# Two MoE layers: the experts' order as a matmul of one-hot places, and overflow counted before the first SwiGLU block

## The chip, the cores and the metric

The kernel runs on one core of one Trainium2 chip. The metric is device microseconds of one execution. Five engines work side by side, each in the order of its own program: TensorE (PE, matmuls), VectorE (DVE), ScalarE (ACT), GpSimd (POOL) and SyncE (SP, which here only issues transfers). They wait for one another by semaphores. Transfers run on 16 DMA engines.

## The reference, cut to what matters

Two decoder layers over 1024 tokens of width 1024. Each has a mixer (attention with a state space in layer 0, a convolution module in layer 1) and then a mixture of 32 experts: each token goes to two of them, and every expert is two matmuls around a SwiGLU.

```python
counts = jnp.bincount(eid, length=MOE_EXPERTS)      # eid: the expert of each of 2 * 1024 slots
...
def expert_block(args):
    xb, e = args
    gu = xb @ w_gate_up[e]                          # 1024 x (2 * 512)
    return (jax.nn.silu(gu[:, :EXPERT_FF]) * gu[:, EXPERT_FF:]) @ w_down[e]   # 512 x 1024
```

All is float32. The gate-up weights of one expert are 4096 KB and the down weights 2048 KB, so one layer reads 32 times 6 MB.

## The kernel before

`moe(k, layer)` is run twice. It has two stages.

**Routing.** PE turns the token tiles and forms the router's logits. DVE picks the group and the two experts of each token (one-hot table `M`), counts the tokens per expert and gives each token a rank in its expert. PE turns this into tables: which token stands in which row of which expert. The first three experts (`FIXED = 3`) keep their number as their place. The other 29 are sorted by their count, and arithmetic on the sorted position `nth` gives each its `place` in the order in which experts are computed (lines 1602 to 1611). `fold_sorted` (lines 1613 to 1615) is the one-hot of the places: row p has a one in the column of the place of expert p modulo 32.

From the places DVE then forms `order`, the list of expert numbers by place, in four steps on 32 x 32 tables of each partition: compare all places with all columns (line 1616), multiply by the expert's number (line 1619), sum over the last axis (line 1642) and cast to an integer (line 1643). Between these stand the row indices of the late experts (`row_index`, which needs the product at line 1438) and `yidx`, the indices by which results are written (lines 1622 to 1624, which need the products at line 1440).

**Experts.** For each place q the 128-row tokens are gathered by POOL (`gather`), turned on PE (line 1448), copied with a gain by DVE (`xT_evacuate`, line 1628) and then taken in blocks of 32 rows: gate and up on PE (line 1466), silu on ACT, the product and a transpose on DVE (`hidden`, lines 1635 and 1639), down on PE (line 1481), a copy on ACT, a scatter by POOL. An expert has 2 to 4 such blocks, 84 in a layer.

**The weights' stream.** SP issues all loads of weights in order. Those of the experts at places 0 to 2 do not depend on the routing, except the down weights of place 2. Gate-up weights have four buffers and down weights three. At place 3 SP waits for `order_ready`, reads the expert's number and loads its gate-up weights. It then waits for `over_ready` before it loads the down weights of place 2, since that buffer, `wd[2]`, holds the routing tables until then. From there on each load waits until PE has finished with the buffer's last user (`gu_done`, `d_done`).

**Overflow.** An expert with more tokens than its blocks hold sends the rest to a loop at the end. `count_overflow` finds how many tiles that takes, `place_overflow` gives them numbers, `index_overflow` computes the rows of the overflowing tokens (three steps on ranks, lines 1679 to 1681, then lines 1683 to 1685) and raises `over_ready`. In the order of DVE's program:

```python
            sort_weights()                       # sum and cast of order, then order_ready
            dve.wait_ge(turned, 1)
            xT_evacuate(0, CAP[0], xT_ready)     # PE's first gate-up block waits for this
            count_overflow()
            place_overflow()
            for n in range(NB):
                hidden(n)
                ...                              # the next expert's xT_evacuate
                if n == 0:
                    index_overflow()
```

Of the kernel before, what the change touches and what calls it, by code (L numbers as in the profile page):

```python
# [1033 lines left out]
def moe(k, layer):  # L1034
# [13 lines left out]
    with ExitStack() as ctx:  # L1048
# [18 lines left out]
        def early(shape):  # L1067
            n = math.prod(shape[1:])
            flat = tables[:, used[0]:used[0] + n]
            used[0] += n  # L1070
            assert used[0] <= KF * D, used
            return shaped(flat, shape)
# [57 lines left out]
        fold = behind[2]  # L1130
        wrap, hf = early([P, NE]), early([P, NE])
        empty_y, yf = part_of(acts, 512, [P, P // TB, NE]), part_of(acts, 640, [P, P // TB, NE])
        order_f = early([P, NE])
        cap_e, excess = early([P, NE]), early([P, NE])
        extra, incl, shift, oe = behind[3], behind[4], behind[5], sb("oe", [P, MAX_OVER])
        one_row = behind[6]
# [15 lines left out]
        both_ready, ranked, rows_ready, tabled = sem("both_ready"), sem("ranked"), sem("rows_ready"), sem("tabled")  # L1152
        tab_ready, spread, h_index, y_index, order_ready = sem("tab_ready"), sem("spread"), sem("h_index"), sem("y_index"), sem("order_ready")
        fold_ready, chosen, v_ready = sem("fold_ready"), sem("chosen"), sem("m_v_ready")
        over_ready, padded, table_made = sem("over_ready"), sem("padded"), k.dma_sems[layer]["table_made"]
        dve_link, pool_link = sem("m_dve_link"), sem("m_pool_link")
        gu_loaded = [k.dma_sems[layer]["gu_loaded0"]] + [sem(f"gu_loaded{p}_") for p in range(1, 4)]
# [150 lines left out]
        def _(pool):  # L1308
# [16 lines left out]
            link(pool.iota(slot_ids[:], [[T, 2], [1, NT]], base=0, channel_multiplier=NT))  # L1325
            link(pool.tensor_copy(eid[:], iota_i[:, 0:NE]))
            link(pool.tensor_copy(place[:, 0:FIXED], iota_i[:, 0:FIXED]))
            link(pool.iota(iota_i[:], [[TB // 2, 2], [TB, P // TB], [1, TB // 2]], base=0, channel_multiplier=0))
            link(pool.tensor_copy(pos_row[:], iota_i[:]))
            link(pool.tensor_copy(slot_next[:], slot_ids[:].rearrange("p j i -> p (j i)")))  # L1330
# [72 lines left out]
        def _(pe):  # L1403
# [31 lines left out]
            pe.matmul(ps[:, SPREAD, 0:FIXED], tabT[:], fold[:, 0:FIXED], start=True, stop=True).then_inc(spread, 1)  # L1435
            pe.wait_ge(tab_ready, 3)
            pe.wait_ge(fold_ready, 1)
            pe.matmul(ps[:, TOTALS, 0:NE], tabT[:], fold_sorted[:], start=True, stop=True).then_inc(spread, 1)
            for b in range(P // TB):
                mm = pe.matmul(ps[:, RANKS, b * NE:(b + 1) * NE], tabT_rows[:, b, :], fold_sorted[:], start=True, stop=True)  # L1440
# [75 lines left out]
        def _(dve):  # L1516
# [96 lines left out]
            link(tt(fold_sorted[:], fold[:], place[:], ALU.mult))  # L1613
            link(dve.tensor_reduce(place_col[:], fold_sorted[:], AX.X, ALU.add))
            ts(fold_sorted[:], eid[:], place_col[:, 0:1], None, ALU.is_equal).then_inc(fold_ready, 1)
            link(tt(cmp[:], eid[:, :].unsqueeze(2).to_broadcast([P, NE, NE]), place[:, :].unsqueeze(1).to_broadcast([P, NE, NE]), ALU.is_equal))  # L1616
            dve.wait_ge(spread, 2)
            row_index(ps[:, TOTALS, FIXED:NE], FIXED, NE)
            link(tt(cmp[:], cmp[:], eid[:, :].unsqueeze(1).to_broadcast([P, NE, NE]), ALU.mult))  # L1619
            dve.wait_ge(spread, 3)  # L1620
            rows = ps[:, RANKS, 0:P // TB * NE].rearrange("p (b e) -> p b e", e=NE)
            link(ts(empty_y[:], rows, 0.0, float(PAD), ALU.is_equal, ALU.mult))
# [10 lines left out]
            def hidden(n):  # L1633
# [3 lines left out]
                if n >= 2:  # L1637
                    dve.wait_ge(d_done, n - 1)
                dve.transpose(hhT[:, n % 2, :], hh[:, n % 2, :]).then_inc(hhT_ready, 1)

            def sort_weights():
                link(dve.tensor_reduce(order_f[:], cmp[:], AX.X, ALU.add))  # L1642
                dve.tensor_copy(order[:], order_f[:]).then_inc(order_ready, 1)

            def weigh_choices():
                dve.wait_ge(ex_out, 1)
# [21 lines left out]
            def place_overflow():  # L1668
                link(dve.tensor_tensor_scan(incl[:], one_row[:], extra[:], 0.0, ALU.mult, ALU.add))
                link(dve.tensor_copy(n_over[:], incl[:, NE - 1:NE]))  # L1670
                link(tt(cmp[:], incl[:].unsqueeze(1).to_broadcast([P, MAX_OVER, NE]), eid[:].unsqueeze(2).to_broadcast([P, MAX_OVER, NE]), ALU.is_le))
                link(dve.tensor_reduce(oe[:], cmp[:], AX.X, ALU.add))
                link(ts(oe[:], oe[:], float(NE - 1), None, ALU.min))
                link(dve.tensor_copy(over_expert[:], oe[:]))
                link(tt(shift[:], incl[:], extra[:], ALU.subtract))
                link(stt(out=shift[:], in0=shift[:], scalar=float(P), in1=cap_e[:], op0=ALU.mult, op1=ALU.subtract))

            def index_overflow():
                link(tt(E[:], rank[:].rearrange("p e i -> p i e"), in_tiles(cap_e[:], NE), ALU.is_lt))
                link(tt(W[:], rank[:].rearrange("p e i -> p i e"), in_tiles(shift[:], NE), ALU.add))  # L1680
                link(stt(out=W[:], in0=E[:], scalar=float(PAD), in1=W[:], op0=ALU.mult, op1=ALU.add))
                for j in range(2):
                    link(tt(Msel[:, j, :, :], M[:, j, :, :], W[:], ALU.mult))
                link(dve.tensor_reduce(posf[:], Msel_flat, AX.X, ALU.add))
                link(dve.tensor_copy(pos[:], posf[:]))
                dve.sem_inc(over_ready, 1)

            sort_weights()
            dve.wait_ge(turned, 1)
            xT_evacuate(0, CAP[0], xT_ready)  # L1690
            count_overflow()
            place_overflow()
            for n in range(NB):
                q, tl = blocks_of[n]
                hidden(n)
                if tl == 0 and q + 1 < NE:
                    dve.wait_ge(turned, q + 2)
                    xT_evacuate((q + 1) % 2, CAP[q + 1], xT_ready)
                if n == 0:
                    index_overflow()  # L1700
                if n == 3:
                    weigh_choices()
# [606 lines left out]
```

## Time and profile before

| | us |
|---|---|
| median of three runs | 2042.64 |
| lowest and highest of them | 2038.26, 2043.83 |
| the profiled execution, its own time | 2038.71 |
| span of its trace | 2037.0 |

| engine | busy us | share of the span |
|---|---|---|
| PE | 1861.3 | 91% |
| PE weight loads (beside the matmuls) | 1136.4 | 56% |
| DVE | 886.7 | 44% |
| ACT | 427.2 | 21% |
| POOL | 405.7 | 20% |

The busy time of PE is that of pipelined matmuls whose ends are modelled, so a busy PE is not one at its peak. The two expert stages lie at about 545 to 1035 and 1502 to 1998 us of the span; the routing of layer 0 lies at about 495 to 545 us. All times below are from the start of the span. PEclk in a row is the granted TensorE clock as a share of 2.4 GHz: 0.50 is 1.2 GHz.

### The profile page before, as it was taken

To read this page: it belongs to the slowest core of one execution; us is meant where nothing else is said; L and a number is where in the kernel's file an instruction comes from. 1 tells how busy PE (TensorE), PEld (TensorE's weight loads), DVE (VectorE), ACT (ScalarE), POOL (GpSimd) and SP (SyncE) were. 2 spreads that over 40 slices of the span, in tenths; PEclk is the share of its full clock that TensorE was granted. 3 is DMA by queue.
4 is the path that set the end of the run, shared out by engine and by line. 5 is a ranking of instruction groups with operands and counts; after the bars stand their busy time and mean duration, and the time that the engine had idled before them with its cause. 6 is when DMAs were issued, how large, how long until landed. Compare 5 with 4: busy or idle time off the path is not lost. (4 is left out here: it accounts for less than half of the span.)

```text
span 2037.0 us, 46991 instructions
## 1 busy us (share of the span) xinstructions
PE 1861.3 (91%) x20566; PEld 1136.4 (56%) x20566; DVE 886.7 (44%) x1980; ACT 427.2 (21%) x965; POOL 405.7 (20%) x524
## 2 busy tenths in 40 slices
PE   7999999999699999998959999799969999999892
PEld 5677766666466666555645444345546666655551
DVE  3666666564721111111135999893271121111114
ACT  2433332345011111100123122133401111101010
POOL 2211111012122222212123011120112222222210
PEclk9999999999699999999979999899979999999996
DMA  9300000044699999999987456413589999999997
GB/s 324 81 11 1 11 11 10 0 186 170 259 421 420 428 423 427 423 429 426 421 316 207 87 113 134 108 32 134 205 321 421 425 426 426 426 426 425 427 411 289
DMA packets 94256, 541.95 MB, mean 266 GB/s; under 512 B 23366, under 2 KB 46970, under 8 KB 76392
## 3 DMA queue, kind: packets, MB, share of 16 engines
q1 hardware_dynamic: 68376, 479.13, 57.5%
q0 software_dynamic: 23040, 51.43, 9.1%
q10 hardware_dynamic: 2640, 8.44, 1.0%
q8 instruction: 160, 2.62, 0.5%
q14 instruction: 40, 0.33, 0.1%
HBM read 504.29 MB, written 43.03 MB: 269 GB/s over the span
## 5 line engine op out<-in xcount | busy, mean ns | idle before, releaser
L1635 DVE TENSOR_TENSOR acts<-acts,ps 128x128 f32<-128x128 f32 x168 | 66.8, 397 | 681.8 <-ACT acts L1293 681.5
L1466 PE MATMUL ps<-wgu,xT 128*32 128x256 f32 x5376 | 312.1, 385 | 16.0 <-issue 16.0
L1354 POOL DMA_INDIRECT y_rows<-rows_in_out,yidx x168 | 166.7, 992 | 751.7 <-ACT rows_in_out L1287 741.7
L1466 PEld LDWEIGHTS ps<-wgu,xT 128*32 128x32 f32 x5376 | 174.5, 111 | 134.9 <-issue 29.1
L1481 PE MATMUL ps<-wd,acts 128*32 128x256 f32 x3520 | 209.9, 379 | 0.0
L1293 ACT ACTIVATE acts<-ps 128x128 f32<-128x128 f32 x168 | 46.6, 277 | 673.5 <-PE ps L1466 673.5
L1466 PE MATMUL ps<-x_res,xT 128*32 128x256 f32 x2816 | 163.7, 385 | 11.6 <-issue 11.6
L1466 PE MATMUL ps<-early_gu,xT 128*32 128x256 f32 x2560 | 152.0, 391 | 7.4 <-DVE xT L1628 4.1
L1481 PEld LDWEIGHTS ps<-wd,acts 128*32 128x32 f32 x3520 | 115.9, 110 | 74.0
L1466 PEld LDWEIGHTS ps<-x_res,xT 128*32 128x32 f32 x2816 | 92.9, 111 | 73.3 <-issue 18.6
L2231 DVE SCALAR_TENSOR_TENSOR conv<-dd,par,conv 128x256 f32<-128x256 f32 (+1 forms) x255 | 131.4, 591 | 0.2
L1466 PEld LDWEIGHTS ps<-early_gu,xT 128*32 128x32 f32 x2560 | 84.2, 113 | 66.3 <-issue 13.3
L865 PEld LDWEIGHTS ps<-m_hT,early_gu 128*128 128x128 f32 x1024 | 116.1, 192 | 4.7 <-issue 3.3
L865 PE MATMUL ps<-m_hT,early_gu 128*128 128x128 f32 x1024 | 116.9, 275 | 0.8 <-DMA early_gu<-in_w_in 0.8
L1858 PE MATMUL ps<-c_hT,early_wd 128*128 128x512 f32 x256 | 112.7, 593 | 3.5 <-ACT sig L2019 3.3
L1287 ACT ACTIVATE rows_in_out<-ps 128x256 f32<-128x256 f32 x168 | 64.4, 384 | 243.3 <-PE ps L1481 243.3
L1894 PE MATMUL ps<-w_pw,c_hT 128*128 128x512 f32 x256 | 112.4, 593 | 1.5 <-ACT c_hT L2036 1.5
L1866 PE MATMUL ps<-c_hT,early_wd 128*128 128x512 f32 x256 | 112.5, 592 | 0.0
L1481 PE MATMUL ps<-early_wd,acts 128*32 128x256 f32 x1856 | 110.9, 379 | 0.0
L1628 DVE TENSOR_TENSOR xT<-ps,g_exp 128x384 f32<-128x384 f32 (+2 forms) x128 | 59.0, 502 | 100.1 <-PE ps L1448 100.1
L919 PE MATMUL ps<-w_out_sb,m_yT 128*128 128x512 f32 x192 | 85.2, 596 | 0.0
L1858 PEld LDWEIGHTS ps<-c_hT,early_wd 128*128 128x128 f32 x256 | 48.4, 190 | 64.5 <-issue 64.1
(354 smaller groups left out, 2216.4 us busy)
## 6 DMA issues: line engine op xcount, KB each, us to landing
wgu<-in_moe_w_gate_up SPq DMA_DIRECT2D x32, 4096.0 KB, 30.0
wd<-in_moe_w_down SPq DMA_DIRECT2D x42, 2048.0 KB, 27.8
early_gu<-in_moe_w_gate_up SPq DMA_DIRECT2D x18, 4096.0 KB, 29.9
x_res<-in_moe_w_gate_up SPq DMA_DIRECT2D x14, 4096.0 KB, 25.7
early_wd<-in_moe_w_down SPq DMA_DIRECT2D x22, 2048.0 KB, 23.7
early_wd<-in_conv_w_pw SPq DMA_DIRECT2D x22, 512.0 KB, 5.5
conv<-prod POOLq DMA_DIRECT2D x20, 512.0 KB, 4.5
x_res<-x_park SPq DMA_DIRECT2D x2, 4096.0 KB, 39.4
```

What stands on the lines that cost most here:

```text
L865: mm = pe.matmul(ps[:, bank, (t % 4) * P:(t % 4 + 1) * P], w_x[:, j, t * P:(t + 1) * P], hT[:, j, :], start=(j == 0), stop=(j == KD - 1))
L919: mm = pe.matmul(ps[:, bank, :], attn_T[p][:, j, :] if j < 4 else yT[:, j, :], w_out[:, j, 512 * half:512 * half + 512], start=(j == 0), s ...
L1287: act.activation(y[:, n % YB, :], ps[:, Y + n % 2, 0:D // 4], ACT.Copy).then_inc(y_ready, 1)
L1354: pool.indirect_dma_start(out=y_quarters, out_offset=bass.IndirectOffsetOnAxis(ap=yidx[:, tl, q:q + 1], axis=0), in_=y[:, n % YB, :], in_o ...
L1466: mm = pe.matmul(ps[TB * g:TB * g + TB, GU + n % 2, 0:2 * P].rearrange("p (a f) -> p a f", a=2), xT[:, q % 2, j, TB * tl:TB * tl + TB], wg ...
L1481: mm = pe.matmul(ps[TB * g:TB * g + TB, Y + n % 2, 0:D // 4], hhT[:, n % 2, TB * j:TB * j + TB], wd[q % 3][:, j, D // 4 * g:D // 4 * g + D ...
L1628: tt(xT[:, p, 4 * half:4 * half + 4, 0:tokens], ps[:, TRN + half, :].rearrange("p (k t) -> p k t", k=4)[:, :, 0:tokens], g_exp[:, 4 * half ...
L1635: tt(hh[:, n % 2, :].rearrange("q (k f) -> q k f", k=KF), by_k(sg[:, n % 2, :]), by_k(ps[:, GU + n % 2, P:2 * P]), ALU.mult).then_inc(hh_r ...
L1858: mm = pe.matmul(ps[:, GATE, :], wg[:, p, j, :], hT[:, j, HALF * h:HALF * h + HALF], start=(j == 0), stop=(j == KD - 1))
L1866: mm = pe.matmul(ps[:, LIN + n % 2, :], wa[:, p, j, :], hT[:, j, HALF * h:HALF * h + HALF], start=(j == 0), stop=(j == KD - 1))
L1894: mm = pe.matmul(ps[:, BACK + half, :], yT[:, j, :], w_pw2[:, j, 512 * half:512 * half + 512], start=(j == 0), stop=(j == CT - 1))
L2231: ins = dve.scalar_tensor_tensor(out=out[s], in0=dd[:, s, q + k0:q + k1], scalar=par[:, c, 2 * q - 1 + s:2 * q + s], in1=out[s] if r else ...
```

## The change

Three edits, all in `moe`, so all are made once in each layer.

1. `order` is no longer formed on DVE from 32 x 32 tables. POOL makes a table `e_of_p` ahead of time (three more instructions): row p is p in all 32 columns for p under 32 and zero below. PE multiplies it with `fold_sorted`, ahead of the product that `row_index` needs, and every output row is then the list of experts by place. DVE waits for that product and copies 32 rows of it out of PSUM as integers. The steps at lines 1616, 1619, 1642 and 1643 go.
2. `count_overflow` stands ahead of the wait for `turned` and of the first `xT_evacuate`, where the two last steps of `order` stood.
3. The three steps on ranks leave `index_overflow` and become `shift_ranks`, called after `place_overflow`, so ahead of the first `hidden`.

```diff
@@ POOL, ahead of the routing
+            link(pool.iota(iota_i[:, 0:NE], [[0, NE]], base=0, channel_multiplier=1))
+            link(pool.tensor_copy(e_of_p[:], iota_i[:, 0:NE]))
+            link(pool.affine_select(out=e_of_p[:], in_=e_of_p[:], compare_op=ALU.is_ge, fill=0.0, base=NE - 1,
+                                    pattern=[[0, NE]], channel_multiplier=-1))
@@ PE
             pe.wait_ge(fold_ready, 1)
+            pe.matmul(ps[0:NE, TABLE, 2 * P:2 * P + NE], e_of_p[:], fold_sorted[:], start=True, stop=True).then_inc(order_spread, 1)
             pe.matmul(ps[:, TOTALS, 0:NE], tabT[:], fold_sorted[:], start=True, stop=True).then_inc(spread, 1)
@@ DVE
             ts(fold_sorted[:], eid[:], place_col[:, 0:1], None, ALU.is_equal).then_inc(fold_ready, 1)
-            link(tt(cmp[:], eid[:, :].unsqueeze(2).to_broadcast([P, NE, NE]), place[:, :].unsqueeze(1).to_broadcast([P, NE, NE]), ALU.is_equal))
+            dve.wait_ge(order_spread, 1)
+            dve.tensor_copy(order[0:NE, :], ps[0:NE, TABLE, 2 * P:2 * P + NE]).then_inc(order_ready, 1)
             dve.wait_ge(spread, 2)
             row_index(ps[:, TOTALS, FIXED:NE], FIXED, NE)
-            link(tt(cmp[:], cmp[:], eid[:, :].unsqueeze(1).to_broadcast([P, NE, NE]), ALU.mult))
             dve.wait_ge(spread, 3)
...
-            def sort_weights():
-                link(dve.tensor_reduce(order_f[:], cmp[:], AX.X, ALU.add))
-                dve.tensor_copy(order[:], order_f[:]).then_inc(order_ready, 1)
...
-            def index_overflow():
+            def shift_ranks():
                 link(tt(E[:], rank[:].rearrange("p e i -> p i e"), in_tiles(cap_e[:], NE), ALU.is_lt))
                 link(tt(W[:], rank[:].rearrange("p e i -> p i e"), in_tiles(shift[:], NE), ALU.add))
                 link(stt(out=W[:], in0=E[:], scalar=float(PAD), in1=W[:], op0=ALU.mult, op1=ALU.add))
+
+            def index_overflow():
                 for j in range(2):
...
-            sort_weights()
+            count_overflow()
             dve.wait_ge(turned, 1)
             xT_evacuate(0, CAP[0], xT_ready)
-            count_overflow()
             place_overflow()
+            shift_ranks()
```

The order of DVE's instructions in layer 0 before, from the end of the place arithmetic to the first steps after the first copy of tokens (`xT`). In these rows `wd` stands for the routing tables, which lie in that buffer, and `early_gu` for tables that lie behind the first expert's weights:

```order
L1616 TENSOR_TENSOR wd<-early_gu,wd 128x1024
L1590 TENSOR_SCALAR wd<-ps 128x29
...
L1619 TENSOR_TENSOR wd<-wd,early_gu 128x1024
L1622 TENSOR_SCALAR acts<-ps 128x128
L1623 SCALAR_TENSOR_TENSOR acts<-ps,acts 128x128
L1624 TENSOR_SCALAR yidx<-acts,quarter 128x128
L1642 TENSOR_REDUCE wd<-wd 128x32
L1643 CAST order<-wd 128x32
L1628 TENSOR_TENSOR xT<-ps,g_exp 128x4x96 x2
L1657 MEMSET wd 128x3
```

The same place of DVE's program now, where every line number behind the new lines is 6 higher at first and 4 higher at the end:

```order
L1623 CAST order<-ps 32x32
L1596 TENSOR_SCALAR wd<-ps 128x29
...
L1628 TENSOR_SCALAR acts<-ps 128x128
L1629 SCALAR_TENSOR_TENSOR acts<-ps,acts 128x128
L1630 TENSOR_SCALAR yidx<-acts,quarter 128x128
L1659 MEMSET wd 128x3
L1661 TENSOR_SCALAR wd<-wd 128x29
...
L1668 SCALAR_TENSOR_TENSOR early_gu<-wd,early_gu 128x32 x7
L1634 TENSOR_TENSOR xT<-ps,g_exp 128x4x96 x2
L1671 SCALAR_TENSOR_TENSOR early_gu<-early_gu 128x32
```

The cast of `order` now stands ahead of the row indices, the three 1024-element steps are gone, and the fourteen instructions of `count_overflow` (lines 1659 to 1668) stand between `yidx` and the first copy of tokens.

PE before, from the product that gives the first three experts' rows (128x3) to the first gate-up block (`early_gu,xT`):

```order
L1435 MATMUL ps<-early_gu,wd 128x3
L1438 MATMUL ps<-wd 128x32
L1440 MATMUL ps<-wd,rows_in_out 128x32 x4
L1448 MATMUL ps<-ident,rows_in_out 128x2x4x16 x8
L1466 MATMUL ps<-early_gu,xT 32x256 x32
```

And now:

```order
L1440 MATMUL ps<-early_gu,wd 128x3
L1443 MATMUL ps<-wd 32x32
L1444 MATMUL ps<-wd 128x32
L1446 MATMUL ps<-wd,rows_in_out 128x32 x4
L1454 MATMUL ps<-ident,rows_in_out 128x2x4x16 x8
L1472 MATMUL ps<-early_gu,xT 32x256 x32
```

One matmul with 32 output rows and 32 columns is added ahead of the others; nothing else moves on PE.

## Rows read from the trace of the kernel before

**Rows 1.** Waits of PE, 540 to 1080 us; columns: total us, times, longest.

```profile
PE ps L1466 <- issue: 15.5, 5, 4.9
```

**Rows 2.** Layer 0's experts by stretch; us, PE, PEld, DVE, ACT, POOL, PEclk, DMA, GB/s.

```profile
600.00:840.00 240.00, 240.00 (x4228) 145.97 (x4220) 45.95 (x120) 28.18 (x85) 59.34 (x59) 1.00 1.01 424
840.00:1010.00 170.00, 155.58 (x2648) 94.26 (x2644) 28.27 (x74) 17.47 (x53) 35.15 (x35) 0.97 1.01 425
```

**Rows 3.** Waits of SP, 490 to 640 us.

```profile
SPq L1208 <- DVE order L1643: 44.2, 1, 44.2
```

**Rows 4.** SP's issues in time, layer 0; columns: start us, us, what.

```profile
545.00 0.36 SPq L1181 DMA_DIRECT2D x_res<-in_moe_w_gate_up  x1
556.93 0.33 SPq L1184 DMA_DIRECT2D wd<-in_moe_w_down  x1
561.22 0.34 SPq L1181 DMA_DIRECT2D early_gu<-in_moe_w_gate_up  x1
```

**Rows 5.** DVE in time, layer 0; in brackets the idle time before and its releaser.

```profile
540.39 1.22 DVE L1619 TENSOR_TENSOR wd<-wd,early_gu 128x1024 f32<-128x1024 f32 x1
541.64 0.29 DVE L1622 TENSOR_SCALAR acts<-ps 128x128 f32<-128x128 f32 x1
...
542.49 1.21 DVE L1642 TENSOR_REDUCE wd<-wd 128x32 f32<-128x1024 f32 x1
543.74 0.18 DVE L1643 CAST order<-wd 128x32 int32<-128x32 f32 x1
543.83 1.01 DVE L1628 TENSOR_TENSOR xT<-ps,g_exp 128x384 f32<-128x384 f32 x2
544.77 0.17 DVE L1659 TENSOR_SCALAR wd<-wd 128x29 f32<-128x29 f32 x1
...
547.68 0.23 DVE L1669 TENSOR_TENSOR_SCAN early_gu<-early_gu 128x32 f32<-128x32 f32 x1
...
551.68 0.39 DVE L1635 TENSOR_TENSOR acts<-acts,ps 128x128 f32<-128x128 f32 x1 [0.18 <-ACT acts L1293]
...
553.25 0.62 DVE L1679 TENSOR_TENSOR wd<-wd 128x256 f32<-128x256 f32 x1
...
555.03 0.88 DVE L1683 TENSOR_TENSOR wd<-wd 128x256 f32<-128x256 f32 x2
...
556.67 0.17 DVE L1685 CAST pos<-posf 128x16 int32<-128x16 f32 x1
```

**Rows 6.** Gate-up loads issued at 545, 561 and 595 us; last number: us to landing.

```profile
x_res<-in_moe_w_gate_up SPq DMA_DIRECT2D x1, 4096.0 KB, 13.8
...
early_gu<-in_moe_w_gate_up SPq DMA_DIRECT2D x1, 4096.0 KB, 15.5
...
wgu<-in_moe_w_gate_up SPq DMA_DIRECT2D x1, 4096.0 KB, 15.1
```

**Rows 7.** PE in time, layer 0.

```profile
538.87 0.60 PE L1438 MATMUL ps<-wd 128*128 128x32 f32 x2 [4.64 <-DVE wd L1615]
539.28 1.90 PE L1440 MATMUL ps<-wd,rows_in_out 128*128 128x32 f32 x8
540.99 1.95 PE L1448 MATMUL ps<-ident,rows_in_out 128*128 128x128 f32 x8
544.90 6.32 PE L1466 MATMUL ps<-early_gu,xT 128*32 128x256 f32 x64 [1.97 <-DVE xT L1628]
...
552.18 3.66 PE L1466 MATMUL ps<-early_gu,xT 128*32 128x256 f32 x64
```

**Rows 8.** POOL in time, layer 0: the last of its constants.

```profile
505.40 0.22 POOL L1342 TENSOR_SCALAR early_gu<-early_gu 128x32 f32<-128x32 f32 x1
```

**Rows 9.** DVE in time, layer 0: its first step on the logits.

```profile
517.28 0.46 DVE L1534 TENSOR_TENSOR c_rows<-ps,m_rstd 128x288 f32<-128x288 f32 x1 [2.31 <-PE ps L1414]
```

**Rows 10.** PE in time, layer 1: its first gate-up block.

```profile
1502.52 5.39 PE L1466 MATMUL ps<-early_gu,xT 128*32 128x256 f32 x64 [2.10 <-DVE xT L1628]
```

**Rows 11.** Busy time of line 1466 alone, by stretch; columns: us, PE, PEld, PEclk, DMA, GB/s.

```profile
544.90:550.00 5.10, 5.10 (x48) 2.37 (x52) 0.50 0.99 361
```

More of the change, by code:

```diff
@@ L1132, in moe @@
         empty_y, yf = part_of(acts, 512, [P, P // TB, NE]), part_of(acts, 640, [P, P // TB, NE])
-        order_f = early([P, NE])
+        e_of_p = early([P, NE])
         cap_e, excess = early([P, NE]), early([P, NE])
@@ L1154, in moe @@
         fold_ready, chosen, v_ready = sem("fold_ready"), sem("chosen"), sem("m_v_ready")
+        order_spread = sem("order_spread")
         over_ready, padded, table_made = sem("over_ready"), sem("padded"), k.dma_sems[layer]["table_made"]
```

## The prediction

> **What bounds the kernel now.** The waits of PE come first. In layer 0's experts, PE stands idle in five stretches, 15.5 us together, marked "issue", which means that it waited for nothing that the profile shows; a wait for a transfer on the queue before the gate-up matmuls looks like this [rows 1]. The busy time by stretch tells which: from 600 to 840 us PE and the DMA engines are both full (DMA share 1.01, 424 GB/s), from 840 to 1010 us PE is busy for 155.58 of 170 us while the DMA share stays 1.01 [rows 2]. So the expert stage ends with the weights' stream. PE holds it up only where SP must wait for a buffer, and a shift of PE by less than 15 us at the start is taken back in PE's later gaps, unless it makes the stream late.
>
> Next comes what starts the stream. SP waits 44.2 us for the cast of `order` [rows 3]; the cast ends at 543.92 and the first routed load, gate-up of place 3, is issued at 545.00, the down weights of place 2 at 556.93 (after the cast of `pos`, which ends at 556.84, raises `over_ready`), gate-up of place 4 at 561.22 [rows 4, 5]. The first of these finds an empty queue and lands 13.8 us after its issue. Of the next ones, that of place 4 lands after 15.5 us and that of place 6 after 15.1 [rows 6]: they stand in a queue for about 1.7 and 1.3 us. That is how much later SP could issue them without a hole in the stream. This 1.3 us is the number that decides here.
>
> **The order by a matmul.** Gone from DVE are two table products of 1.22 us (lines 1616 and 1619, one row of the two is shown), a reduction of 1.21 and a cast of 0.18 [rows 5]: 3.83 us. New is a cast of 32 x 32 from PSUM, which I price at the old cast's 0.18, and a wait for PE. The new matmul stands ahead of line 1438, whose 0.60 us is that of a product starting from rest; four of its kind in a row take 1.90, so 0.475 each [rows 7]. I take 0.45 for it, between 0 (its load hidden) and 0.60. It starts where line 1438 starts now, 538.87, so it ends by 539.4; with 0.1 us to DVE and the cast, `order` is ready at 539.7 instead of 543.92, 4.2 us earlier, and SP, with its present 1.08 us from ready to issue, loads at 540.8.
>
> All that is queued behind the new matmul is late by its 0.45 us: line 1440 ends at 541.6 instead of 541.18, and the turned tokens of place 0 at 543.4 instead of 542.94 [rows 7]. DVE waits for them: line 1622, which starts at 541.64 now because the table product holds DVE up, starts at 541.7 then. So of 3.83 us only the 1.4 us behind `yidx` (542.49 to 543.92) come off the way to the first copy of tokens; the 2.44 us ahead of it turn into a wait for PE. The three new POOL instructions work on tables of 32 columns, like the one that ends POOL's constants in 0.22 us, so they add about 0.7 us there. In layer 0 the constants are done at 505.62 and DVE's first step on the logits, which asks for them, waits for PE until 517.28 [rows 8, 9]; I cost them at nothing. Without that cover they would cost their 0.7 us once in each layer.
>
> **Overflow counted first.** `count_overflow` runs from 544.77 to 547.68, 2.91 us [rows 5], now beside PE's first gate-up block. It will run from about 542.5 to 545.45, with PE idle: the turned tokens are there at 543.4. The copy of tokens then starts at 545.45 instead of 543.83, and PE's first block, 1.07 us behind it as now (543.83 to 544.90), at 546.5 instead of 544.90 [rows 5, 7]. That is 1.6 us later: 2.91 in, 1.45 out, and 0.1 from the matmul.
>
> **Ranks shifted first.** `place_overflow` takes 3.82 us (547.68 to 551.50) and the three rank steps 1.78 (553.25 to 555.03) [rows 5]. After a copy that ends at 546.5 they are done at 552.1. The first block lasts 6.32 us in layer 0 and 5.39 in layer 1, against 3.66 at full clock [rows 7, 10]: the granted clock is 0.50, that is 1.2 GHz, for its first 5 us, in which 48 of its 64 instructions ran [rows 11]; 64 at that pace would be 6.8 us. So PE's block ends at 551.9 to 552.9 (551.22 now) and `hidden(0)` follows without waiting for DVE. From the end of the block to `over_ready` it is 5.62 us now (551.22 to 556.84); without the rank steps 3.84. The down weights of place 2 are issued at 555.8 to 556.8, between 0.1 and 1.1 us earlier than now.
>
> The Trainium skill ("TensorE: Matmul & The Clock Gate", Part 1, on the clock gate) says that the half rate is the default, that sustained activity releases it, and that the point of release moves from run to run. The two first blocks agree. By that rule a later start may lose less than 1.6 us where the release comes at the same moment, and more where it moves with the block; the page alone gives no other sum than the rows do.
>
> **The sum.** The early gate-up load brings nothing by itself: issued at 540.8 and alone in the queue, it lands at 554.6 instead of 558.8, and what comes next in the stream, the down weights of place 2, waits for `over_ready`, which hardly moves. The DMA engines just stand idle before that load instead of before the first one. Then all gate-up loads from place 4 on follow PE. In layer 0 PE's blocks are late by 0.7 to 1.7 us (end of the first block), in layer 1 by 1.6 with the present pace and by 3.0 if all of that block ran at half clock (6.8 against 5.39 us). I take the 1.6 of the start. The queue takes 1.3 of it; the stream, and with it the end of the layer, is late by 0.3 us. Bounds for a layer: -1.1, if the earlier down weights push the whole stream forward and PE's shift is hidden, and +1.7 (3.0 less 1.3). Two layers: 0.6 us, from -2.2 to +3.4. On the profiled execution's own time that is 2038.71 + 0.6 = 2039.3; the median of the runs shown lies 3.9 us above that execution, so I put it at 2042.64 + 0.6 = 2043.2.
>
> **The rivals.** *The early load moves the stream.* If the gate-up load of place 3 were what the stream waits for, both layers would end 4.2 us earlier: 2042.64 - 8.4 = 2034.2. For it: SP's longest wait in the routing is for `order` [rows 3], and PE later lacks weights [rows 1]. Against it: the second load is bound to `over_ready`, and the third to PE's third block.
>
> *PE's late start goes through in full.* If the 1.3 us of queueing are not room (gathers and scatters share the engines, and would leave a hole at another place), all that PE is late arrives at the end: 1.6 to 3.0 us in each layer, so +3.2 to +6.0; with the middle of 2.3 us, 2047.2. It decides from the point where the shift of PE's third block exceeds the queueing of the gate-up loads of places 4 to 7. For it: these loads have only 1.3 to 1.7 us to spare. Against it: PE and DMA are both full between 600 and 840 us, so a hole early on has to be larger than that queue.
>
> *The order isn't earlier.* If SP waited for something else at the same moment, or the cast of `order` were held up on DVE, the first load would stay near 545. As the early load is worth nothing in my sum, the time would be the same 2043.2; only the trace would tell.
>
> **How the numbers follow.** The forecast has 0.68, the early stream 0.07, the late start in full 0.20, the unchanged order 0.05. The likeliest case's own range is 2040.4 to 2046.0. The three runs of before reach 4.4 below and 1.2 above their median, so I let the range go down to 2036.5 (2040.4 less most of those 4.4), which leaves out the early stream, and up to 2048.0, which takes in most of the late start. What can be told from no change is about 0.3%, 6.1 us. Faster than 2036.5: the early stream and a little of the spread, 0.09. Slower than 2048.8: the upper end of the late start only, 0.05. The rest, 0.86, is the same.
>
> **What the profile of the changed kernel would show.** Right: `order` cast at about 539.7 on the clock of this trace, 4.2 us earlier relative to the routing's products, and its load about 1.1 us behind; DVE idle for PE ahead of the row indices and of line 1622's step; the first gate-up block 1.6 us later relative to `yidx`; `over_ready` at about the same distance from `yidx`; PE's later waits for weights shorter, and the end of each expert stage within 2 us of now. Wrong: the down weights of place 2 issued more than 2 us earlier, or no DMA hole before them (then the stream moves); or the gate-up loads of places 4 to 7 landing in 13.8 us, with the end of the layer late by as much as PE (then there was no room).

## The result and the profile after

| | before | changed |
|---|---|---|
| median, 22 runs each on one chip | 2042.71 us | 2045.1 us |
| lowest to highest | 2038.26 to 2045.2 | 2040.56 to 2050.09 |
| ratio (95% interval) | | 1.0015 (1.0009 to 1.0022) |
| profiled execution: its time, its span | 2038.71, 2037.0 | 2045.2, 2043.4 |
| the same pair again on another chip, 19 and 11 runs | 2044.09 | 2042.78, ratio 0.9998 (0.9989 to 1.0007) |

The change costs 2.4 us on the first chip (by the ratio 1.8 to 4.5) and nothing that can be told on the second (by the ratio -2.2 to +1.4). The two intervals do not overlap, and no run here shows why the chips differ. In either case it is far smaller than the 6.1 us that the prediction called measurable.

The two profiled spans differ by 6.4 us, but most of that isn't the change. The mixer ahead of layer 0 took 1.8 us longer (from the span's start to the first transposition of layer 0's routing, 497.05 against 495.25), and the stretch between the two expert stages 2.45 us longer (422.10 against 419.65); neither holds a changed instruction. Of the ten profiles further below, seven have that stretch between 421.3 and 422.9 and three between 419.7 and 420.8, with and without the change's parts: it varies by itself. So from here on stages are compared from a mark inside each of them: the start of DVE's first cast of row indices (tile `hidx`, 128x3), which no edit moves. It is at 535.01 us in layer 0 and 1492.56 in layer 1 before, 536.80 and 1498.32 now.

DVE in layer 0 of the changed kernel; the rows before are [rows 5]:

```profile
540.13 0.38 DVE L1621 TENSOR_SCALAR wd<-early_gu,wd 128x32 f32<-128x32 f32 x1
540.98 0.18 DVE L1623 CAST order<-ps 32x32 int32<-32x32 f32 x1 [0.47 <-PE ps L1443]
541.55 0.19 DVE L1596 TENSOR_SCALAR wd<-ps 128x29 f32<-128x29 f32 x1 [0.39 <-PE ps L1444]
...
543.25 0.29 DVE L1628 TENSOR_SCALAR acts<-ps 128x128 f32<-128x128 f32 x1 [0.98 <-PE ps L1446]
...
543.91 0.29 DVE L1630 TENSOR_SCALAR yidx<-acts,quarter 128x128 int32<-128x128 f32 x1
544.12 0.17 DVE L1661 TENSOR_SCALAR wd<-wd 128x29 f32<-128x29 f32 x1
...
545.44 1.54 DVE L1668 SCALAR_TENSOR_TENSOR early_gu<-wd,early_gu 128x32 f32<-128x32 f32 x7
547.02 1.02 DVE L1634 TENSOR_TENSOR xT<-ps,g_exp 128x384 f32<-128x384 f32 x2
...
557.99 0.17 DVE L1689 CAST pos<-posf 128x16 int32<-128x16 f32 x1
```

The cast of `order` ends 4.36 us behind the mark instead of 8.91. The 2.44 us of table products ahead of `yidx` have become three waits for PE (0.47, 0.39 and 0.98 us), so `yidx` is cast only 0.17 us earlier. `count_overflow` (544.12 to 547.0) now stands where PE has nothing to do, and the copy of tokens starts 10.22 us behind the mark instead of 8.82.

PE in the same stretch; before is in [rows 7]:

```profile
540.66 0.29 PE L1443 MATMUL ps<-wd 128*32 128x32 f32 x2 [4.64 <-DVE wd L1621]
540.87 0.64 PE L1444 MATMUL ps<-wd 128*128 128x32 f32 x2
541.32 1.90 PE L1446 MATMUL ps<-wd,rows_in_out 128*128 128x32 f32 x8
543.03 1.95 PE L1454 MATMUL ps<-ident,rows_in_out 128*128 128x128 f32 x8
548.10 6.25 PE L1472 MATMUL ps<-early_gu,xT 128*32 128x256 f32 x64 [3.12 <-DVE xT L1634]
```

The new matmul holds up the next one by 0.21 us. PE then stands for 3.12 us, 1.97 before [rows 7], and its first gate-up block starts 11.30 us behind the mark, not 9.89: 1.41 us later; in layer 1 it is 1.26 (11.22 against 9.96).

SP's issues in layer 0; before is in [rows 4]:

```profile
542.24 0.36 SPq L1182 DMA_DIRECT2D x_res<-in_moe_w_gate_up  x1
558.25 0.33 SPq L1185 DMA_DIRECT2D wd<-in_moe_w_down  x1
564.34 0.34 SPq L1182 DMA_DIRECT2D early_gu<-in_moe_w_gate_up  x1
...
581.06 0.34 SPq L1182 DMA_DIRECT2D wgu<-in_moe_w_gate_up  x1
```

Counted from the mark, the gate-up load of place 3 is issued at 5.44 (9.99 before), the down weights of place 2 at 21.45 (21.92), the gate-up load of place 4 at 27.54 (26.21). The first two are earlier, the third is later, and place 5 is later by the same 1.33 us (44.26 against 42.93): from place 4 on SP waits for PE's blocks.

Stretches of layer 0 of the changed kernel; the columns are those of [rows 2]:

```profile
555.00:558.50 3.50, 3.50 (x64) 2.11 (x66) 3.02 (x8) 0.00 (x0) 0.00 (x0) 1.00 0.02 8
566.80:601.80 35.00, 35.00 (x628) 21.23 (x624) 7.30 (x22) 3.97 (x12) 8.90 (x9) 1.00 1.00 406
601.80:836.80 235.00, 234.84 (x4140) 142.34 (x4133) 44.52 (x116) 27.80 (x84) 56.99 (x57) 1.00 1.01 424
```

The same last two stretches before, shifted by the distance of the marks:

```profile
565.01:600.01 35.00, 35.00 (x628) 21.20 (x624) 7.36 (x23) 4.25 (x13) 8.07 (x8) 1.00 1.00 416
600.01:835.01 235.00, 235.00 (x4148) 142.68 (x4140) 44.49 (x116) 27.52 (x83) 58.02 (x58) 1.00 1.01 424
```

In the first row the DMA engines do nothing (share 0.02): the data of the early load have been moved (it counts as landed at 556.5) and `over_ready` is still to come. This is where the 4.5 us went. The next two rows against those before show where time is lost: 406 instead of 416 GB/s over 35 us, or 0.35 MB, which takes 0.8 us at 424 GB/s. Then both streams run at the same rate, so nothing gives it back. The last down block of layer 0 ends 506.84 us behind the mark, 505.31 before; in layer 1 505.97 and 505.39. These rows place 0.8 of layer 0's 1.53 us; the rest isn't placed by them.

PE's waits behind that, 540 to 1080 us, against [rows 1]:

```profile
PE ps L1472 <- issue: 16.0, 6, 5.0
...
PE ps L1472 <- DVE xT L1634: 3.1, 1, 3.1
```

In layer 0 PE waits for weights as long as before (16.0 and 15.5 us) although it started 1.41 us later: there its lateness is not taken out of these waits, and the stream has become late with it. In layer 1 the same waits are 14.4 us against 15.5 before, so one stage doesn't settle what is taken; the part on the prediction takes the mean of six.

### The profile page after: what moved, and what is told of

Same layout as the page of the kernel before. It is cut to its first block and busy times, and to the rows that moved or that the text cites. A ratio compares the mean times of both kernels' runs of the same rounds, so it can differ in the third digit from the quotient of the medians.

```text
span 2043.4 us, 46997 instructions
## 1 busy us (share of the span) xinstructions
PE 1866.5 (91%) x20570; PEld 1139.9 (56%) x20570; DVE 880.0 (43%) x1974; ACT 427.3 (21%) x965; POOL 405.5 (20%) x530
## 5 line engine op out<-in xcount | busy, mean ns | idle before, releaser
L1472 PE MATMUL ps<-wgu,xT 128*32 128x256 f32 x5376 | 312.5, 385 | 15.4 <-issue 15.4
```

The lines of the kernel that those rows point to most:

```text
L1472: mm = pe.matmul(ps[TB * g:TB * g + TB, GU + n % 2, 0:2 * P].rearrange("p (a f) -> p a f", a=2), xT[:, q % 2, j, TB * tl:TB * tl + TB], wg ...
```

## The experiments

Three theories stand against each other. *Early load*: the early load of place 3 moves the expert stage. *Queue* (the forecast): PE's lateness is mostly taken from time in which loads only queue. *Stream*: the early load is worth nothing, the gate-up loads from place 4 on follow PE, and the end of the stage follows them in full. What follows each run is its ratio to the kernel before on the same chip with the 95% interval, and the end of the last down block behind the mark for layers 0 and 1 of its profile (before: 505.31, 505.39).

**The order by a matmul, alone.** DVE's work is called in its old places:

```
 dve.wait_ge(turned, 1)
 xT_evacuate(0, CAP[0], xT_ready)
+count_overflow()        # was ahead of the copy
 place_overflow()
-shift_ranks()           # back into index_overflow
```

> Only the matmul for the order is kept; count_overflow is back behind the first copy of tokens and the rank steps are back in index_overflow. PE's first gate-up block should start about 0.4 us earlier than before, counted from the routing's product of places, and order be ready 4.5 us earlier. Theory 'stream' (the end of an expert stage follows PE's first block through the gate-up issues of place 4 on, and the early load of place 3 is worth nothing): -0.9 us over both layers against before, so about 3.3 below the changed kernel. Theory 'queue' (the first 1.3 us of a shift of PE are free, as in the prediction): -0.8 to 0 against before. Theory 'early load' (the load of place 3 moves the stream): -8.4 us.

Measured: 1.0000 (0.9991 to 1.0008), 2040.81 against 2041.16. The first block starts 9.30 and 9.20 us behind the mark (9.89, 9.96 before), the gate-up load of place 4 is issued 1.2 and 0.4 us earlier and the stage ends at 504.43 and 504.59, 0.9 and 0.8 us earlier. Not the 4 us for each layer that *early load* asks for.

**The change without the early count.** `count_overflow` back behind the first copy, all else as changed.

```
-count_overflow()
 dve.wait_ge(turned, 1)
 xT_evacuate(0, CAP[0], xT_ready)
+count_overflow()
 place_overflow()
```

> The changed kernel with count_overflow alone moved back behind the first copy of tokens (the rank steps stay ahead of the first hidden block). PE's first block starts about 0.4 us earlier than before. DVE then works without a wait from the copy to over_ready, so over_ready comes about 0.4 us earlier than before. Theory 'stream': as the first run, -0.9 us against before. If the early count were not what costs, the time stays at that of the changed kernel, +2.4. Theory 'queue': -0.8 to 0.

Measured: 1.0004 (0.9994 to 1.0014). First block at 9.29 and 9.22, ends 504.07 and 504.84. Beside the changed kernel (11.30 and 11.22; 506.84 and 505.97) the early count is the one part that makes PE late, by 2.0 us, and the stage ends 2.8 and 1.1 us later with it in these profiles.

**The change without the early rank steps.** `shift_ranks()` is called in front of `index_overflow()` again, `count_overflow` stays ahead.

> The changed kernel with the three rank steps alone moved back into index_overflow. PE's first block stays 1.3 to 1.4 us late; over_ready comes 1.8 us later than in the changed kernel, because DVE only waits longer for the first silu. If the down load of place 2 sets the stream: 1.8 us per layer on top, +6 against before. If the gate-up issues behind PE set it: +2.4, as the changed kernel. Theory 'queue': +0.6 to +2.

Measured: 1.0010 (1.0001 to 1.0019). First block at 11.30 and 11.22 as in the changed kernel; the down weights of place 2 are issued at 23.16 and 23.46 (21.45 and 20.23 with the early rank steps); in layer 1 part of that is a longer first block, 6.56 against 5.12 us. Ends 506.10 and 507.91. So the rank steps, moved ahead, make up for what the count costs `over_ready`; without them it is later than before (21.92, 21.84).

**The change with a late order.** The cast of `order` is moved behind the first copy of tokens:

```
-dve.wait_ge(order_spread, 1)
-dve.tensor_copy(order[0:NE, :], ps[0:NE, TABLE, 2 * P:2 * P + NE]).then_inc(order_ready, 1)
 ...
 xT_evacuate(0, CAP[0], xT_ready)
+dve.wait_ge(order_spread, 1)
+dve.tensor_copy(order[0:NE, :], ps[0:NE, TABLE, 2 * P:2 * P + NE]).then_inc(order_ready, 1)
 place_overflow()
```

> The changed kernel with the cast of the order, and so its load, put about 7 us later (behind the first copy of tokens), 2.5 us later than in the kernel before; PE's first block and over_ready stay within 0.2 us. Theory 'stream': no difference to the changed kernel, +2.4 against before, within 0.6 us. Theory 'early load': up to 14 us above the changed kernel.

Measured: 1.0003 (0.9994 to 1.0011). `order` is ready at 11.34 and 11.24, 7.0 us later than in the changed kernel, and the load of place 3 is issued at 12.41 instead of 5.44. The stage ends at 506.06 and 505.28, not later than the changed kernel's 506.84 and 505.97. This settles it for *early load*: 7 us of order are worth nothing, since the next load waits for `over_ready` in either case.

**PE late by 6 us.** Kernel before, with five more table products of 1.22 us on DVE (their result isn't used) ahead of the first copy:

```
 sort_weights()
+for _ in range(5):
+    link(tt(cmp[:], cmp[:], eid[:, :].unsqueeze(1).to_broadcast([P, NE, NE]), ALU.mult))
 dve.wait_ge(turned, 1)
```

> The kernel before with five more table products of 1.22 us on DVE behind the cast of the order, so the first gate-up block, over_ready and all behind them are 6.1 us later in each layer, the load of place 3 is not. Theory 'stream' (the end follows the gate-up issues behind PE one for one): +12.2 us, 2053.4 beside a before of 2041.2. Theory 'queue' (1.3 us of a shift of PE are free in each layer): +9.6. If the DMA engines alone set the end and PE had 15 us of slack in its later waits: within 2 us of before.

Measured: 1.0051 (1.0035 to 1.0066), 2053.81 against 2044.09. First block at 16.19 and 16.25, ends 511.08 and 511.83, 5.8 and 6.4 us later for a start 6.3 us later. The interval, 7.2 to 13.5 us, holds both what *queue* and what *stream* expected; the ends exclude room of several us. But they don't tell what carries the delay: `over_ready` moved by the same 6.2 us, so the down weights of place 2 (28.07 and 28.11) are 6.2 and 6.3 us later, beside 5.1 and 6.9 us for the load of place 4. The next run and the one with the down weights early and PE late part the two.

**The down weights of place 2 late, PE not.** Kernel before, `over_ready` raised only after the third hidden block:

```
 link(dve.tensor_copy(pos[:], posf[:]))
-dve.sem_inc(over_ready, 1)
 ...
 hidden(n)
+if n == 2:
+    dve.sem_inc(over_ready, 1)
```

> The kernel before with over_ready raised behind the third hidden block instead of right behind index_overflow, so the down load of place 2 is issued 5.3 us later and, since SP issues in order, the gate-up load of place 4 about 1.2 us later; nothing moves on PE or DVE. If the down load of place 2 sets the stream: +5 us per layer, +10. Theory 'stream' (the gate-up issue of place 4 sets it): +1.2 per layer, +2.4. Theory 'queue': 0 to +2.

Measured: 1.0028 (1.0016 to 1.0040). The first block is unmoved (9.89, 9.95); the down weights of place 2 are issued at 27.13 and 26.60, 5.2 and 4.8 us later; the gate-up load of place 4, behind them on SP, at 28.23 and 27.70, and place 5 at 43.19, 0.26 from its old 42.93. Ends 510.21 and 508.63: 4.9 and 3.2 us later. The stretch ahead of that down load and the one behind it, in this run:

```profile
557.00:563.00 6.00, 6.00 (x120) 3.63 (x112) 2.05 (x6) 0.94 (x3) 2.06 (x2) 1.00 0.08 30
563.00:568.00 5.00, 5.00 (x100) 3.00 (x94) 0.55 (x2) 0.66 (x2) 1.03 (x1) 1.00 0.88 297
```

This hole of 6 us at a DMA share of 0.08 costs 4.9 us at the end, with PE's first block on time; layer 1 loses 3.2. The load of place 4, 2.0 and 2.3 us later, doesn't carry that alone, since place 5 follows only 0.3 and 0.6 us later. The down load of place 2 is a place of its own where the stream can become late.

**The changed kernel again.** The same code on another chip.

> The changed kernel itself once more, on the chip of the other runs. If its cost is the shift of PE's first block (1.41 and 1.27 us in the two layers of its first profile): +2.4 us against before, and a stage of experts from the first row index to the last down product of 506 to 507 us, against 505.3 and 505.4 before.

Measured: 0.9998 (0.9989 to 1.0007), 2042.78 against 2044.09. The order of events is that of the first profile (first block 11.29 and 11.22, the load of place 4 at 26.92 and 26.79), ends 505.55 and 506.85. So each layer's end scatters by about a microsecond from one profile to the next (506.84 and 505.55 in layer 0, 505.97 and 506.85 in layer 1), and two profiles don't tell why the cost shows in the median of one chip and not of the other.

**The opposite case: down weights early, PE late.** The changed kernel with `place_overflow` ahead of the first copy too, and `index_overflow` ahead of the first hidden block:

```
 count_overflow()
+place_overflow()
 dve.wait_ge(turned, 1)
 xT_evacuate(0, CAP[0], xT_ready)
-place_overflow()
 shift_ranks()
+index_overflow()
```

> The changed kernel with place_overflow too ahead of the first copy of tokens, and index_overflow right behind the rank steps, ahead of the first hidden block. So PE's first block and the gate-up issues from place 4 on come about 5.2 us later than in the kernel before, while over_ready and the down load of place 2 come about 3.1 us earlier. Theory 'stream' (the end follows the gate-up issues behind PE in full): +5.2 us per layer, +10.4. Theory 'queue' (about 1 us of it is room): +4 per layer, +8. If the down load of place 2 alone sets the end, as the run with over_ready 5 us late could be read: -3 per layer, -6.

Measured: 1.0073 (1.0056 to 1.0089), 2055.08 against 2042.53 (4 and 17 runs). The down weights of place 2 are issued at 18.67 and 18.60, 3.2 us earlier than before; the gate-up load of place 4 at 31.16 and 30.32, 5.0 us later. Ends 510.31 and 509.88: 5.0 and 4.5 us later. Its stretch in front of that load (issued at 567.61):

```profile
561.50:567.50 6.00, 6.00 (x120) 3.60 (x116) 0.71 (x2) 0.69 (x3) 1.99 (x2) 1.00 0.10 38
```

PE is full in it (6.00 of 6.00 us) and the DMA engines stand idle at 0.10. The end followed the gate-up load of place 4 alone; the early down load gave nothing.

**PE busy during the routing.** The order by a matmul (the first experiment), with 6 and 8 useless 128x128 products on PE ahead of its two waits in the routing, into a PSUM bank that isn't read then:

```
+def warm(n):
+    for _ in range(n):
+        pe.matmul(ps[:, LOGITS, 0:P], ident[:], ident[:], start=True, stop=True)
+warm(6)     # ahead of the first row indices
 ...
+warm(8)     # ahead of the new matmul
```

> The matmul for the order alone (as in the first run), and on PE 6 and 8 matmuls of no use (identity by identity into a bank that nothing reads) in its idle time behind the rank products and behind the first row product, so that the granted clock is 2.4 GHz when the routing's last products and the first gate-up block run. The first block should start about 1 us earlier than in the first run and last 3.66 us instead of 5.7, so PE's third block ends about 3.5 to 4.6 us earlier than before, over_ready about 1.8. Theory 'stream': -3.5 to -4.6 us per layer, -7 to -9 against before. If over_ready or the DMA engines then set the end: -1.8 per layer, -3.6. Theory 'queue' (the queue is always full): -0.8 to 0. If the matmuls of no use don't raise the clock: -0.9, or slower by what they are in the way.

Measured: 0.9972 (0.9961 to 0.9983), 2038.27 against 2044.09: 3.5 to 8.0 us faster than the kernel before; the changed kernel's median on this chip is 2042.78. First block at 7.73 and 7.36, the down weights of place 2 at 19.64 and 19.25, the load of place 4 at 23.93 and 22.44, ends 502.76 and 500.77, that is 2.6 and 4.6 us earlier. PE in time, layer 0 of this run:

```profile
535.30 3.75 PE L1434 MATMUL ps<-ident 128*128 128x128 f32 x16
540.08 0.22 PE L1449 MATMUL ps<-wd 128*32 128x32 f32 x2 [1.03 <-DVE wd L1627]
540.23 0.41 PE L1450 MATMUL ps<-wd 128*128 128x32 f32 x2
540.48 1.06 PE L1452 MATMUL ps<-wd,rows_in_out 128*128 128x32 f32 x8
541.56 1.28 PE L1460 MATMUL ps<-ident,rows_in_out 128*128 128x128 f32 x8
543.95 6.20 PE L1478 MATMUL ps<-early_gu,xT 128*32 128x256 f32 x64 [1.11 <-DVE xT L1640]
```

The same time in three stretches; the last three numbers are the granted clock, the DMA share and GB/s:

```profile
533.00:538.90 5.90, 5.41 (x42) 4.51 (x34) 5.40 (x20) 0.00 (x0) 1.32 (x1) 0.50 0.00 0
538.90:542.70 3.80, 2.74 (x21) 2.21 (x20) 2.64 (x12) 0.00 (x0) 1.99 (x2) 0.95 0.64 178
542.70:548.00 5.30, 4.19 (x41) 1.97 (x44) 4.61 (x19) 0.00 (x0) 0.99 (x1) 0.50 1.03 424
```

From 538.9 to 542.7 the granted clock is 0.95 and the routing's products take 1.06 and 1.28 us instead of 1.90 and 1.95 [rows 7]. Then it is 0.50 again, and the first gate-up block is no shorter than before (6.20 against 6.32). The gain is the earlier start. The time of this profiled run, 2044.86, is the highest of the seven, for a reason that the last section shows; the other six lie between 2036.73 and 2039.2.

**Denser products.** The same with 288 columns a product (3, then 4 and one of 128 columns, and one of each behind the transposition of place 0), so that the first block too should run at 2.4 GHz.

> The kernel with matmuls of no use once more, with wider ones (288 columns) and two more between the turned tokens and the first gate-up block, where the granted clock fell back to 1.2 GHz in the first try. The first block should start as there, about 2.3 us earlier than before, and now last 3.7 to 5 us instead of 5.1 to 6.2, so the gate-up load of place 4 comes about 1 to 2 us earlier than there; over_ready stays, since DVE works without a wait up to it. If the gate-up issues set the end: 3.5 to 4.5 us per layer below before, -7 to -9. If the down load of place 2 sets it: no more than the first try, -5 to -6. If the clock still falls: the same -5 to -6, or worse by what these matmuls are in the way.

Measured: 0.9993 (0.9980 to 1.0006), median 2039.77 against 2042.53, in two groups: eight runs from 2036.7 to 2041.2 and four from 2046.3 to 2048.3. PE in time, layer 0 of its profile:

```profile
544.20 3.66 PE L1480 MATMUL ps<-early_gu,xT 128*32 128x256 f32 x64 [0.41 <-DVE xT L1643]
```

And the stretch of that block:

```profile
544.20:547.90 3.70, 3.70 (x65) 2.09 (x66) 3.19 (x16) 0.00 (x0) 0.62 (x1) 1.00 1.01 428
```

The first block runs at a granted clock of 1.00 and takes 3.66 us, and the load of place 4 is issued at 21.13, 2.8 us earlier than with the sparser products. But the down weights of place 2 stay at 19.36 (19.64), and so does the end: 502.47 (502.76). Now these down weights bind.

## Why the prediction was right in the time, and which step was not

The measured median lies 2.4 us over that of before where 0.6 was forecast, inside the likeliest case's range of -2.2 to +3.4. That says little by itself: the range is 5.6 us wide, it holds the unmoved time too, and it overlaps with the rival in which the lateness arrives in full (+3.2 to +6.0). What was right has to be read from the traces.

*The order by a matmul: right.* Ready 4.55 us earlier relative to the mark (4.69 in layer 1) against 4.2; the new matmul costs 0.21 us ahead of the next one against 0.45; the table products ahead of `yidx` became waits for PE, as worked out. That the early load is worth nothing is shown by the late order, which was 7 us later and ended no later. The rivals in which the early load moves the stream, and in which the order isn't earlier, are out.

*Overflow counted first: right.* First block 1.41 and 1.26 us later against 1.6. With the count behind the copy the delay is gone (9.29 and 9.22), so it is this part that causes it.

*Ranks shifted first: right in place, a little low.* The down weights of place 2 are issued 0.47 and 1.61 us earlier, against 0.1 to 1.1; layer 1 had the shorter first block (5.12 us).

*The queue takes 1.3 of the 1.6 us: this step failed.* It read the difference between a lone load's 13.8 us and the 15.1 to 15.5 us of later ones [rows 6] as room in which these could be issued later without harm. If that were so, the gate-up loads of places 4 to 7, 1.33 us later in layer 0 and 0.99 in layer 1, would land that much faster. Over both layers they took 15.5 us on the mean before (eight loads), 15.3 in the changed kernel and 14.9 in its repeat; only 0.2 to 0.6 us were given back. In layer 0 these are, for places 4 and 5:

```profile
early_gu<-in_moe_w_gate_up SPq DMA_DIRECT2D x1, 4096.0 KB, 14.7
wgu<-in_moe_w_gate_up SPq DMA_DIRECT2D x1, 4096.0 KB, 16.4
```

Against 15.5 [rows 6] and 15.9 us before, place 4 gave 0.8 us and place 5 took 0.5 more. In the repeat the two took 15.4 and 15.1 us, so which load gives way isn't settled. Nor are the 13.8 us of the lone load a floor: the load of place 3, issued into an empty queue, took 14.3 and 14.4 us in the changed kernel and 14.8 and 15.0 in its repeat, where the queued load of place 6 took 14.3 and 14.6.

In its place the runs show this. Over all 24 stages profiled (twelve kernels, two layers), the last down block ends near the later of two marks: 483.2 us behind the issue of the down weights of place 2, and 479.2 us behind that of the gate-up load of place 4. Both constants are fitted to these stages; 21 of the 24 ends lie within about 0.9 us of it, the other three (layer 1 of the late down weights and of the two runs with useless products) 1.2 to 1.7 us earlier. Holding one mark and moving the other bears it out:

| kernel, layer 0 | down weights of 2 | gate-up of 4 | later of +483.2, +479.2 | end |
|---|---|---|---|---|
| before | 21.92 | 26.21 | 505.4 | 505.31 |
| changed | 21.45 | 27.54 | 506.7 | 506.84 |
| late down weights | 27.13 | 28.23 | 510.3 | 510.21 |
| late PE, early down weights | 18.67 | 31.16 | 510.4 | 510.31 |
| sparse products | 19.64 | 23.93 | 503.1 | 502.76 |
| dense products | 19.36 | 21.13 | 502.6 | 502.47 |

In the kernel before, the two marks are 4.29 us apart in layer 0 and 3.52 in layer 1, and the rule tips at 4.0: they were balanced, to within what the rule misses by. The change pulls them apart to 6.1 us, the first earlier (no gain), the second later (a loss). Over the six stages with the early count and the early rank steps (changed, its repeat, late order) the end is 506.09 us on the mean against 505.35 before: 0.74 us for a layer, 1.5 for two, where the forecast had 0.3 and 0.6 and the rival of the full lateness 1.6 to 3.0. On the same mean the load of place 4 is issued 1.18 us later, so about 0.4 us of the lateness was taken, not 1.3. By the scatter of the six stages (505.28 to 506.85) and with two stages of before, 0.74 is good to some 0.5 us, an estimate; the larger shift of the late PE with early down weights says the same more sharply: 4.95 and 4.96 us at the load of place 4, 5.0 and 4.5 at the end, so 0 to 0.5 us taken. PE's waits for weights agree: 15.0 us on the mean of the six stages (14.4 to 16.0) against 15.5 in both before, so 0.5 us of PE's start, which is 1.33 us later on that mean. The medians put the whole between -1.3 us (the repeat) and +2.4. So the stages put the cost between the forecast and that rival: the term was the right one, and mis-sized.

The loss doesn't show as a hole. With the marks 6.1 us apart the DMA engines don't stand idle between the two issues or behind the second. The changed kernel and the kernel before, layer 0, from just behind the issue of the down weights to 30 us behind the mark:

```profile
558.70:566.80 8.10, 8.10 (x160) 4.85 (x152) 1.41 (x4) 1.32 (x4) 2.26 (x3) 1.00 0.99 356
556.91:565.01 8.10, 8.10 (x158) 4.88 (x152) 1.42 (x4) 1.05 (x3) 3.08 (x3) 1.00 0.97 360
```

What falls is the rate in the 35 us behind that: 416 to 427 GB/s in the 16 stages whose marks lie at most 4.3 us apart, 404 to 415 in the six with 6.1, 385 and 389 in the two of the late PE with early down weights, at a DMA share of 0.96 to 1.02 in all of them. Why engines that look as busy move less wasn't tested.

*What was to show it wrong.* The prediction named gate-up loads of places 4 to 7 landing in 13.8 us, with the end as late as PE. They didn't land in 13.8, and yet part of the lateness arrived: that sign left out the case in which the room is there but small. A sign of being right, shorter waits of PE for weights, came by 0.5 us on the mean and not in layer 0 of the first profile (16.0 against 15.5).

## What to carry to other kernels

When several loads open a stream and each waits for another signal, list for each how long the stream needs from its issue to the end, and look which sum is latest: only that one is worth an instruction, and balance ends where another takes over. The difference between a lone load's landing time and a later one's isn't a reserve to count on: of 1.3 us about 0.4 was there. Work that moves from beside a busy engine to the front of it can cost most of the delay it makes, even where the engine has idle time later, when that engine's progress frees the buffers that the stream waits for.

## What the hardware showed that was not expected

**The clock in the routing was worth more than any move of the routing's instructions.** In the kernel before, PE idles 4.64 us ahead of the last products of the routing, and these take 1.90 and 1.95 us [rows 7]. With fourteen useless products in such gaps the granted clock was 0.95 there (2.4 GHz but for a moment), they took 1.06 and 1.28 us, and the first block started 1.6 and 1.8 us earlier than with the order by a matmul alone, 2.2 and 2.6 earlier than before: the best of all edits here. The clock was at 0.50 (1.2 GHz) again in the first block; behind the denser products it stayed at 1.00, and the block took 3.66 us instead of 6.32.

**The same clock makes runs fall into two groups.** In the profiled runs of both kernels with useless products (2044.86 and 2046.31 us), layer 1's routing ran at half clock. PE in the run with the sparser ones:

```profile
1459.26 2.46 PE L1413 MATMUL ps<-ident,x_res 128*128 128x128 f32 x16 [2.05 <-PEq L120]
1461.70 3.63 PE L1419 MATMUL ps<-w_router,xT 128*128 128x36 f32 x16
1465.13 1.95 PE L1413 MATMUL ps<-ident,x_res 128*128 128x128 f32 x8
1466.88 3.47 PE L1419 MATMUL ps<-w_router,xT 128*128 128x36 f32 x16
```

The stretch from there to the end of these products, with the granted clock third from the end:

```profile
1459.30:1484.00 24.70, 24.48 (x120) 23.95 (x120) 6.80 (x12) 7.76 (x7) 7.75 (x32) 0.52 0.98 403
```

The granted clock is 0.52 over the whole stretch, and 16 products of the router take 3.47 us. PE at the same point of the kernel before, behind a wait of 1.70 us where the run above has 2.05:

```profile
1459.97 1.94 PE L1408 MATMUL ps<-ident,x_res 128*128 128x128 f32 x16 [1.70 <-PEq L120]
1462.41 1.98 PE L1414 MATMUL ps<-w_router,xT 128*128 128x36 f32 x16 [0.51 <-DVE xT L1522]
```

The length of that wait isn't what parts them: the change without the early count has 2.05 us at the same place, and keeps the clock:

```profile
1461.24 1.94 PE L1413 MATMUL ps<-ident,x_res 128*128 128x128 f32 x16 [2.05 <-PEq L120]
1463.68 1.98 PE L1419 MATMUL ps<-w_router,xT 128*128 128x36 f32 x16 [0.51 <-DVE xT L1528]
```

From the first transposition to the mark, layer 1's routing takes 42.2 us in this run and 32.59 in the kernel before. That 9.6 us is about the distance between the groups of the denser kernel, and the mean granted clock of its runs parts them in the same way: 0.961 to 0.964 in the eight, 0.955 to 0.959 in the four. No profile shows one of the eight, so that layer 1's routing keeps its clock in them is inferred. The Trainium skill ("TensorE: Matmul & The Clock Gate", the section on HAM oscillation) says that idle waits between bursts of matmuls return TensorE to half rate; the trace agrees as to the level (0.52), but not that such a wait decides it (2.05 us with the clock kept and lost), and shows that it can stay there for a whole stage in which PE hardly stands (24.48 of 24.70 us busy). Why the clock falls in this stage in some runs and not in others, and whether the useless products in layer 0 have a part in it, was not tested.
